# Both attentions of a transformer kernel: scores of two groups in one visit, values of two in one, shares turned in a visit of their own

**Trace summary.** The page is one execution under the profiler, slowest core; times in us unless marked ns, Lnnn a source line. Parts: engine busy times, 40 slices in busy tenths (PEclk is TensorE's granted clock), DMA queues, the critical chain, the costliest instruction groups (busy, mean ns, idle before and its releaser), DMA issues.

```text
span 1755.1 us, 25539 instructions
## 1 busy us (share of the span) xinstructions
PE 1746.5 (100%) x10100; PEld 1497.9 (85%) x10100; DVE 1226.0 (70%) x1897; ACT 987.2 (56%) x1580; POOL 109.4 (6%) x191
## 2 busy tenths in 40 slices
PE   8999999999999999999999999999999999999999
PEld 7888888888888888888888888888888888888887
DVE  5877765667776777467755787775587648878763
ACT  6666554545555655365545666654565446656551
POOL 1000000701110000000001010000000001100000
PEclk9999999999999999999999999999999999999999
DMA  8435554544343455544553334555354534335552
GB/s 331 183 145 196 191 225 168 225 175 159 140 154 131 165 195 201 217 148 189 192 216 139 127 146 175 209 192 214 129 212 189 216 129 169 138 145 216 192 215 73
DMA packets 45353, 314.74 MB, mean 179 GB/s; under 512 B 5024, under 2 KB 5536, under 8 KB 8240
## 3 DMA queue, kind: packets, MB, share of 16 engines
q1 hardware_dynamic: 44912, 312.54, 47.4%
q10 hardware_dynamic: 288, 0.52, 0.1%
q0 software_dynamic: 32, 0.03, 0.0%
HBM read 312.03 MB, written 1.05 MB: 178 GB/s over the span
## 4 chain that ended last, share of the span: by engine, by line
PE 99%; DMA 0%; DVE 0%; ACT 0%; ACTq 0%; issue 0%
PE P L419 96%; PE P L426 1%; PE P L718 1%; DMA ntm<-x_in 0%; ACT xx L1260 0%; PE P L1138 0%; PE P L620 0%; DVE xx L1811 0%; PE P L1058 0%; PE P L434 0%; PE P L1004 0%; DVE xs L1831 0%; PE P L752 0%; PE P L1081 0%; PE P L952 0%; ACTq L1749 0%
## 5 line engine op out<-in xcount | busy, mean ns | idle before, releaser
L1776 DVE TENSOR_TENSOR wl<-raw,wh 128x2048 fp32r<-128x2048 f32 x287 | 656.5, 2293 | 188.2 <-ACT wh L1232 169.0
L1232 ACT ACTIVATE wh<-raw 128x2048 fp32r<-128x2048 f32 x291 | 551.8, 1900 | 190.4 <-PE P L419 169.2
L419 PE MATMUL P<-xx,wh 128*128 128x512 f32 (+2 forms) x2800 | 652.1, 385 | 0.0
L419 PEld LDWEIGHTS P<-xx,wh 128*128 128x128 f32 (+1 forms) x2800 | 503.1, 188 | 98.0 <-issue 1.7
L419 PEld LDWEIGHTS P<-xx,wl 128*128 128x128 f32 x2688 | 344.3, 191 | 12.4
L419 PE MATMUL P<-xx,wl 128*128 128x256 f32 x2688 | 350.6, 283 | 0.0
L1361 ACT ACTIVATE ft<-P 128x256 f32<-128x256 f32 x240 | 90.3, 382 | 231.6 <-PE P L419 231.6
L419 PE MATMUL P<-wh,fhh 128*128 128x512 f32 x528 | 206.2, 390 | 0.0
L419 PE MATMUL P<-wh,fhl 128*128 128x512 f32 x528 | 205.5, 389 | 0.0
L419 PE MATMUL P<-wl,fhh 128*128 128x512 f32 x528 | 205.5, 389 | 0.0
L1939 DVE TENSOR_TENSOR fg<-P,ft 128x256 f32<-128x256 f32 x240 | 101.7, 424 | 121.2 <-ACT ft L1361 115.8
(11 more groups left out here) (326 smaller groups left out, 1466.2 us busy)
## 6 DMA issues: line engine op xcount, KB each, us to landing
raw<-w_all SPq DMA_DIRECT2D x289, 1024.0 KB, 4.8
nB<-rpb SPq DMA_DIRECT2D x4, 512.0 KB, 7.2
raw<-w_all SPq DMA_DIRECT2D x2, 512.0 KB, 6.6
xs<-x_in SPq DMA_DIRECT2D x1, 1024.0 KB, 7.7
fgb<-post SPq DMA_DIRECT2D x2, 512.0 KB, 6.3
out<-xs SPq DMA_DIRECT2D x4, 256.0 KB, 2.0
C<-cst SPq DMA_DIRECT2D x1, 769.0 KB, 8.4
ntm<-x_in ACTq DMA_DIRECT2D x2, 256.0 KB, 4.8
```

Source lines behind the costliest of these rows:

```text
L419: return t_.on.matmul(o, l, r, start=start, stop=stop, skip_group_check=True)
L1232: a.on.activation(o, i, ACT.Copy).then_inc(*hi.up((m,)))
L1776: v.on.tensor_tensor(o, i, h.bitcast(F32), ALU.subtract).then_inc(*lo.up(m))
```

**Timings so far.**

| | before |
|---|---|
| median of 3 runs | 1755.81 us |
| the profiled execution | 1756.92 us |
| its span in the trace | 1755.1 us |
| TensorE busy | 1746.5 us, 100% |
| TensorE weight loads | 1497.9 us, 85% |
| VectorE busy | 1226.0 us, 70% |
| ScalarE busy | 987.2 us, 56% |
| GpSimd busy | 109.4 us, 6% |
| window 60 to 105 us (neighbourhood attention): TensorE, VectorE, ScalarE busy | 45.00, 39.00, 29.97 us |
| window 398 to 545 us (dilated attention): the same | 147.00, 111.61, 83.72 us |

**Computes.**

```python
def neighbourhood_attention(x, w_qkv, w_o, rpb):
    ...
    qkv = (x @ w_qkv).reshape(b, rows, GRID_W, 3, N_HEADS, HEAD_DIM)
    q, k, v = (jnp.transpose(qkv[:, :, :, i], (0, 3, 1, 2, 4)) for i in range(3))
    q = q * HEAD_DIM ** -0.5
    ...
        sc = jnp.einsum('bhqd,bhrkd->bhqrk', qi, kr).astype(jnp.float32)
        sc = sc + jnp.transpose(bias, (0, 2, 1, 3))[None]
        sc = jnp.where(col_mask[:, None, :], sc, NEG_INF)
        p = jax.nn.softmax(sc.reshape(b, N_HEADS, GRID_W, kh * GRID_W), axis=-1).reshape(sc.shape)
        return jnp.einsum('bhqrk,bhrkd->bhqd', p.astype(vr.dtype), vr)
    ...
    return o @ w_o

def dilated_attention(x, w_qkv, w_o):
    ...
    for g, (window, dil) in enumerate(DIL_GROUPS):
        ...
        o, lse = banded_attention(q * HEAD_DIM ** -0.5, k, v, radius, slopes * dil)
        ...
    alpha = jax.nn.softmax(jnp.stack(lses, axis=0), axis=0)
    o = jnp.einsum('gbsh,gbshd->bshd', alpha, jnp.stack(outs, axis=0).astype(jnp.float32)).astype(x.dtype)
    return o.reshape(b, s, D_MODEL) @ w_o
```

**Patch.** TensorE's visits are put together in another way. In the neighbourhood attention an even couple holds the scores of two groups and then the values of two older groups; an odd couple holds the turning of two groups' shares. In the dilated attention the first couple of each three holds scores and values of two groups, the third the turning of two. Scores of odd groups go to PSUM banks 4 and 5, those of even groups stay in 2 and 3, and the turned shares of a group go into its own scores' banks (the last group's into 2 and 3). The SBUF tiles of shares hold two groups side by side; for this the dilated ones grow from 512 to 768 columns and `dB` shrinks from 1024 to 768. In the neighbourhood attention two groups' outputs share bank 6. The programs of ScalarE and VectorE are put in the matching order. The diff, cut to its core:

```diff
-        AD = arena([("dxp", [128, 2, NK, S], FR)] + att_of("d") +
+        AD = arena([("dxp", [128, 2, NK, S], FR)] + [("d" + n, [128, 768], d) for n, _, d in att] +
                    [("dV", [128, 3, 2, D], F32), ("dq", [128, 6, 512], F32),
-                    ("dD", [128, 2, 512], F32), ("dB", [128, 4, 1024], F32), ("dsmA", [128, 4, 8], F32),
+                    ("dD", [128, 2, 512], F32), ("dB", [128, 4, 768], F32), ("dsmA", [128, 4, 8], F32),
                     ("drb", [128, S], F32)])
         AD["doh"], AD["dol"] = AD["dxp"][:, 0, :, :], AD["dxp"][:, 1, :, :]
         AD["dgb"] = AD["dD"][:, :, :].rearrange("p a b -> p (a b)")
-        AD["dtmp"] = AD["dB"][:, 0:2, :]
+        AD["dtmp"] = AD["dB"][:, :, :].rearrange("p a b -> p (a b)")[:, 0:2048].rearrange("p (a b) -> p a b", a=2)
...
+
+        def sbanks(n):
+
+            return (2, 3) if n % 2 == 0 else (4, 5)
+
+        def slot(s, n, c0, w):
+
+            a = n % 2 * (256 if s == 0 else 384) + c0
+            return slice(a, a + w)
+
+        def ocols(p):
+            return slice(256, 512) if p % 2 and p < 6 else slice(0, 256)
...
                     t_.wait_ge(*va.of("n", s, n, h))
                     for c in range(len(place)):
-                        k = t_.on.transpose(P[b][:, toks(place[c])], pA[h][:, toks(c)], ident)
+                        k = t_.on.transpose(P[b][:, toks(place[c])], pA[h][:, slot(s, n, 128 * c, 128)], ident)
                     k.then_inc(*ta.up(("t", s, n, h)))
                     held[b] = [(aa, "c", s, n, h)]
...
             def values_na(p):
                 b = obank(p)
-                claim(b)
+                if p % 2 == 0 or p > 5:
+                    claim(b)
+                o = P[b][:, ocols(p)]
                 t_.wait_ge(*aa.of("V", 0, p // 4))
                 t_.wait_ge(*aa.of("V", 0, 2 + p // 4))
...
-                        k = mul(P[b][64 * h:64 * h + 64, 64 * y:64 * y + 64],
-                                AN["nV"][:, y, (2 * p + h) * 64:(2 * p + h) * 64 + 64], NTA[h][:, 64 * y:64 * y + 64], True, True)
-                k.then_inc(*ta.up(("o", 0, p)))
+                        k = mul(o[64 * h:64 * h + 64, 64 * y:64 * y + 64],
+                                AN["nV"][:, y, (2 * p + h) * 64:(2 * p + h) * 64 + 64], NTA[h][:, slot(0, p, 64 * y, 64)],
+                                True, True)
+                if p > 5:
+                    k.then_inc(*ta.up(("o", 0, p)))
+                elif p % 2:
+                    k.then_inc(*ta.up(("o", 0, p - 1), ("o", 0, p)))
                 held[b] = [(vx, "ol", 0, p)]
 
             def probs_na(p):
-                probs(0, p, NPA, (4, 5) if p < 7 else (2, 3), (0, 1))
+                probs(0, p, NPA, sbanks(p) if p < 7 else (2, 3), (0, 1))
...
                 for f in range(8):
                     def between():
-                        if f >= 2:
+                        if f >= 2 and f % 2 == 0:
+                            scores_na(f - 2)
+                            scores_na(f - 1)
+                            if f >= 4:
+                                values_na(f - 4)
+                                values_na(f - 3)
+                        if f >= 3 and f % 2:
+                            probs_na(f - 3)
                             probs_na(f - 2)
-                        if f >= 1:
-                            scores_na(f - 1)
-                        if f >= 3:
-                            values_na(f - 3)
 
                     couple(0, 4 + f, [qbank(2 * f + j) for j in range(2)], va, (f,), between)
 
                 def after(i, t):
                     if i == 0:
+                        scores_na(6)
+                        scores_na(7)
+                        values_na(4)
+                        values_na(5)
+                    if i == 4:
                         probs_na(6)
-                        scores_na(7)
-                        values_na(5)
-                    if i == 5:
+                    if i == 6:
                         probs_na(7)
+                    if i == 7:
                         values_na(6)
-                    if i == 7:
+                    if t == 0 and i == 9:
                         values_na(7)
                     output_border(0, i, t)
...
                     for z in range(3):
                         def between():
                             if f and z == 0:
-                                if f >= 2:
-                                    probs_dil(2 * f - 3)
                                 scores_dil(2 * f - 2)
+                                scores_dil(2 * f - 1)
                                 if f >= 2:
                                     values_dil(2 * f - 4)
+                                    values_dil(2 * f - 3)
+                            if f and z == 2:
+                                probs_dil(2 * f - 2)
+                                probs_dil(2 * f - 1)
 
                         couple(2, b0 + 12 + 3 * f + z, [qbank(2 * (3 * f + z) + j) for j in range(2)], va, (f, z), between)
-                        if f and z == 1:
-                            probs_dil(2 * f - 2)
-                            scores_dil(2 * f - 1)
-                            if f >= 2:
-                                values_dil(2 * f - 3)
...
                 def after(i, t):
                     if i == 0:
-                        probs_dil(13)
                         scores_dil(14)
+                        scores_dil(15)
                         values_dil(12)
-                    if i == 3:
+                        values_dil(13)
+                    if i == 4:
                         probs_dil(14)
-                        scores_dil(15)
-                        values_dil(13)
+                    if i == 6:
+                        probs_dil(15)
                     if i == 7:
-                        probs_dil(15)
                         values_dil(14)
                     if t == 0 and i == 9:
                         values_dil(15)
...
             def both_probs(s, n, tA, banks, w=512):
                 for h in range(2):
                     a.wait_ge(*ta.of("t", s, n, h))
-                    if n:
-                        a.wait_ge(*ta.of("o", s, n - 1))
-                    a.on.activation(tA[h][:, 0:w], P[banks[h]][:, 0:w], ACT.Copy).then_inc(*aa.up(("c", s, n, h)))
+                    if n >= 2:
+                        a.wait_ge(*ta.of("o", s, n - 2))
+                    a.on.activation(tA[h][:, slot(s, n, 0, w)], P[banks[h]][:, 0:w], ACT.Copy).then_inc(*aa.up(("c", s, n, h)))
 
             def out_na(p):
                 a.wait_ge(*ta.of("o", 0, p))
...
                 for f in range(8):
                     side_na(f, 0)
-                    if f >= 2:
+                    if f >= 3 and f % 2:
+                        probs_na(f - 3)
                         probs_na(f - 2)
-                    if f >= 1:
+                    if f >= 2 and f % 2 == 0:
+                        exps_na(f - 2)
                         exps_na(f - 1)
                     side_na(f, 1)
-                    if f >= 3:
+                    if f >= 4 and f % 2 == 0:
+                        out_na(f - 4)
                         out_na(f - 3)
                     ahead(f + 6)
 
                 def attend(i):
                     if i == 0:
-                        probs_na(6)
+                        exps_na(6)
+                        out_na(4)
                         out_na(5)
                         exps_na(7)
                     if i == 5:
+                        probs_na(6)
+                    if i == 7:
...
@@ -2013,11 +2043,11 @@
                 v.wait_ge(*ta.of("s", s, n))
                 nr = len(rows)
                 for h in range(2):
-                    if n:
-                        v.wait_ge(*ta.of("t", s, n - 1, h))
+                    if n >= 2:
+                        v.wait_ge(*ta.of("t", s, n - 2, h))
                     q = n % 2 * 2 + h
                     for z, (c0, w) in enumerate(rows):
-                        k = v.on.tensor_tensor_reduce(pA[h][:, c0:c0 + w], P[2 + h][:, c0:c0 + w], bias(h, z), 1.0, -3e38,
+                        k = v.on.tensor_tensor_reduce(pA[h][:, slot(s, n, c0, w)], P[sbanks(n)[h]][:, c0:c0 + w], bias(h, z), 1.0, -3e38,
                                                       ALU.add, ALU.max, sm[:, q, z:z + 1])
                     k.then_inc(*va.up(("r", s, n, h)))
                     v.wait_ge(*va.of("r", s, n, h))
...
@@ -2102,24 +2133,31 @@
                 ahead(6)
                 for f in range(1, 8):
                     part(f, 0)
-                    scores_na(f - 1)
+                    if f % 2 == 0:
+                        for p in (f - 2, f - 1):
+                            scores_na(p)
+                        for p in (f - 2, f - 1):
+                            shares_na(p)
+                    part(f, 1)
                     if f < 7:
                         ahead(f + 5)
-                    shares_na(f - 1)
```

(93 more changed lines are left out.)

**Effect.** New time over old: 0.9984, so close to no change.

| | before | after |
|---|---|---|
| median of 20 runs | 1755.59 us | 1752.80 us |
| all runs | 1754.71 to 1757.62 | 1751.93 to 1755.93 |
| the profiled execution's span | 1755.1 us | 1751.4 us |
| TensorE busy | 1746.5 us | 1741.9 us |
| VectorE, ScalarE busy | 1226.0, 987.2 us | 1228.3, 987.2 us |

The ratio of after to before is 0.9984, with a 95% interval of 0.9978 to 0.9990: 2.8 us less, 0.16%.

A forecast was written before the change was run, and what follows sets the result against it. The prediction took TensorE's own matmuls to bound the kernel: 1755.8 us, less 3.9 for switches saved, plus 1.9 for a new wait, gives 1753.8 us, 8 times in 10 between 1750.5 and 1757.0.

The forecast's parts named there:

- TensorE bounds the kernel: Whole kernel: 99% of the chain that ended last is TensorE's own matmuls; the change adds and removes none there.
- Switches are worth 0.4 us for two groups: Attention visits: switching kinds of matmul costs two groups 0.9 us before, 0.45 plus 0.05 after; about ten pairs, 3.9 us.
- the 0.13 us saved for scores to values: Within a visit on TensorE: the switch from scores to values was estimated at about 0.13 us, like values to projection.
- The rows of the output projection give nothing net: Visits among the output projection's rows: claimed to add nothing net to the 3.9 us saved.
- Each visit pays 0.1 us more on return: First eight projection matmuls after a visit: 2.11 us against 2.00 within a couple; a visit of transposes alone pays almost nothing (0.05).
- A new wait of about 1.9 us: Neighbourhood attention's end: TensorE waits about 1.9 us for group 6's shares, behind VectorE's scores, outputs and 2.28 us weight piece.
- The two points in time behind it: Neighbourhood attention's end: group 6's shares come near 102 us, TensorE at 100.2.
- Elsewhere the other engines keep up: Outside that wait: VectorE (39.00 of 45 us busy) and ScalarE keep up, under 1 us to spare per pair of couples.
- The way to a slower kernel: Neighbourhood couples: VectorE falls behind, TensorE waits 1 to 2 us in each of three pairs; about 1758 us; slower 0.08.

**Why the prediction was right, and where its terms were off.**

The change groups TensorE's attention work so that scores of two groups follow each other, values of two follow each other, and the transposes of the shares stand alone between projection matmuls. The prediction had 1753.8 us, as 3.9 us saved by fewer switches between kinds of matmul, less 1.9 us for a new wait of TensorE; the kernel took 1752.80 us (before 1755.59).

**The main cause of the measured gain is that TensorE changes the form of its array less often.** The form is the part of its 128 rows and 128 columns that a matmul uses; the trace writes it behind the operands. Projection and transposes use 128*128, the neighbourhood attention's scores 64*64, the dilated one's 64*128 and then 64*64, the values 128*64. A change costs 0.14 to 0.18 us on average. With only the order of a visit's scores and values altered, one change more cost 0.14 us in a dilated visit and two cost 0.31 in a neighbourhood one; with two groups' dilated scores ordered by form, two changes fewer in each of eight visits took 2.84 us from the dilated attention and the kernel to 1750.15 us. Counted along TensorE's program, couples and output projection's rows together, the change takes the neighbourhood attention from 26 changes of form to 15 and the dilated one from 66 to 51, 26 fewer in all; at 0.16 us that is 4.2 us, less the 1.46 us that the new wait costs 2.7, and the two attentions' stretches of the trace are 2.73 us shorter.

The Trainium skill's page "TensorEngine Tiling (Array Packing)", section "Tiling Modes", says that going to another tiling mode, not just to another tile, drains TensorE. The traces here agree that a change takes time, 0.14 to 0.18 us on average; the draining itself they don't show. They do show one way in which the pause is seen. TensorE's weight loads in the changed kernel:

```profile
47.54 1.08 PEld L431 LDWEIGHTS P<-nq 64*64 64x64 f32 x48
48.70 1.68 PEld L431 LDWEIGHTS P<-xx,wh 128*128 128x128 f32 x8
...
54.29 0.90 PEld L731 LDWEIGHTS P<-C,npA 128*128 128x128 f32 x8
```

and the matmuls that they are for:

```profile
47.54 1.23 PE L431 MATMUL P<-nq 64*64 64x128 f32 x48
48.70 2.11 PE L431 MATMUL P<-xx,wh 128*128 128x512 f32 x8
...
54.40 1.04 PE L731 MATMUL P<-C,npA 128*128 128x128 f32 x8
```

At a change of form the first weight load begins with the first matmul, at 47.54 and at 48.70 in both views; the transposes, in the projection's form, have theirs at 54.29, 0.11 us ahead of the first matmul at 54.40. All 66 changes of form in the two attentions are like this: the first load starts at most 2 ns ahead of its matmul, where at every step from one kind of work to another within a form it starts 25 ns ahead or more. So part of a weight load was hidden where the form stayed and none where it changed. How much of the 0.16 us is this load, and whether the rest is the array emptying, no run here separates.

Point by point:

- *TensorE bounds the kernel, so only its order matters.* Right: the same 10100 matmuls, 98% of the chain, and VectorE's and ScalarE's busy times stayed.
- *Switches are worth 0.4 us for two groups, 3.9 us in all.* The sum was near the 4.2 us that came, the unit was wrong, and that the sum came near is partly luck: at 0.4 us a pair 1.2 us were forecast for the three pairs of the neighbourhood attention, where 1.80 came (81.02 to 79.22 us with the new wait taken away), and the remaining 2.7 us for the dilated one, where 2.39 came. It counted kinds of work, and gave each of transposes to scores, scores to values and values to projection about the same in both attentions. Measured, two groups saved 0.50 us in the neighbourhood attention and about 0.33 in the dilated one. The step that failed is the 0.13 us saved for scores to values: in the neighbourhood attention that step was 0.16, in the dilated attention nothing was saved by it, since forty scores in a row take 2.05 us where twenty take 1.03; the change of form at the seam of the two groups took its place. The rows of the output projection give nothing net in the neighbourhood attention, as forecast (7 changes of form before and after), and some 0.3 us in the dilated one (12 before, 10 after).
- *Each visit pays 0.1 us more on return, except one of transposes alone.* Off by its exception: the eight projection matmuls behind a visit span 2.09 to 2.12 us whether transposes or values came before, against 2.00 within a couple. It cost little, because transposes themselves hand over to the projection 0.03 us after the last start, where the steps between them are 0.11.
- *A new wait of about 1.9 us for the shares of group 6, since VectorE has two scores, two outputs and a weight piece ahead of them.* It came where it was forecast and was smaller: with the shares moved ahead of the weight piece alone, the stretch fell by 1.46 us and the kernel to 1750.93. The two points in time behind it, the shares near 102 us and TensorE at 100.2, were both some 4 us too late: in the changed kernel TensorE was through with its rows at about 96.4 us and the second head's shares were ready at 97.89 (97.41 and 0.48). At TensorE's point, 0.94 us of that is the earlier start and some 1.8 us what the couples had saved by then (11 changes of form), which the forecast point seems not to take off; the remaining 1.1 us is not accounted for. Only the distance of the two points was near, 1.8 us against 1.5. What made the distance 0.4 us too large can't be told, since the prediction doesn't list all its durations; overlaps that a sum of durations misses were there, such as the two output copies of ScalarE, 0.63 us together, and VectorE's two, 0.75, where one takes 0.4.
- *Elsewhere the other engines keep up.* Right: no wait of TensorE for shares, scores or weights in the couples, in the neighbourhood attention with VectorE's 25.04 busy of 30 us before and 26.48 after (60 to 90 us). The way to a slower kernel, VectorE falling behind in each pair of couples, didn't happen.

So the forecast was 1.0 us too slow: 0.3 by the switches, 0.4 by the wait, 0.2 because it began from a median of 1755.81 us for the kernel before, where twenty runs gave 1755.59, and the rest is rounding and scatter. Nearly all of the net gain lies in the dilated attention: with the change made there alone the kernel took 1752.94 us, with the change made in the neighbourhood attention alone 1755.14, where before was 1755.44.

**What to carry to other kernels.**

Where small matmuls are threaded into a stream of full-array ones, count the changes of the array's form (the `64*64`, `128*64` behind the operands in the trace) along TensorE's program, not the visits or the kinds of work, and put matmuls of one form together, across heads and groups, even inside one step of the algorithm. Price it by start-to-start times of a train and of a train twice as long; what the longer one has less than the double is what grouping saves, and a train that takes the double, as the forty scores here, may hide a change inside itself. Then look for what the new order puts in front of another engine's short, urgent piece: one 2.3 us piece ahead of 1.2 us of shares gave back a third of the gain.

**What the runs showed of the hardware that was not expected.**

- A change of form cost about the same in very different places when several are taken together: 0.155 us each between the neighbourhood attention's scores and values, 0.14 and 0.18 us in the dilated attention. A single one can be cheaper: the step from the projection into the scores was 1.04 us behind the start of its last eight matmuls, where the step into the transposes, without a change, was 0.95, so only 0.09 us more.
- The first couple of the neighbourhood attention began between 32.38 and 34.35 us in seven profiles, with TensorE's program the same up to there. A profile's span can differ by 2 us for that alone, which is most of this change's effect; stretches between marks repeated within 0.1 us (the unchanged 254.16 to 254.19 us between the attentions, the dilated one at 195.68, 195.74 and 195.75 us in three kernels with the same order).
